# Weight slabs as two half transfers each, with half slots given back one by one, in a hybrid decoder layer on eight cores

## The diff under test

Each half slab now has a transfer, a slot and a semaphore of its own. The ring has 18 half slots and 24 from slab 43 on, in the same memory. A half slot is loaded anew when DVE has read the half slab in it. The weights are laid out anew in DRAM, on the host, so that each half slab of 128 x 1024 float32 is contiguous; a partition's row in one transfer is 4 KB instead of 8 KB. The arithmetic and the order of work on every engine are the same.

```diff
-    for i in range(N_SLABS):
-        if i == MORE_FROM:
-            free[0:0] = [(RAW + n, None) for n in range(MORE)]
+    for h in range(2 * N_SLABS):
+        if h == 2 * MORE_FROM:
+            free[0:0] = [(2 * RAW + n, None) for n in range(2 * MORE)]
...
-        raw = sb("raw", [P, RAW, SLAB])
+        raw = sb("raw", [P, 2 * RAW, HALF_SLAB])
...
-            def load(i):
-
-                if RAW_BEFORE[i] is not None:
-                    sp.wait_ge(low_done, 2 * (RAW_BEFORE[i] + 1))
-                if i == MORE_FROM:
-                    sp.wait_ge(s["used"], 2 * (end("i1")))
-                sp.dma_start(raw_of(i), weights[i]).then_inc(raw_in[RAW_SLOT[i]], 16)
+            def load(h):
+
+                if RAW_BEFORE[h] is not None:
+                    sp.wait_ge(low_done, RAW_BEFORE[h] + 1)
+                if h == 2 * MORE_FROM:
+                    sp.wait_ge(s["used"], 2 * end("i1"))
+                sp.dma_start(raw_of(h), weights[h]).then_inc(raw_in[RAW_SLOT[h]], 16)
...
             def high(i):
 
-                act.wait_ge(raw_in[RAW_SLOT[i]], 16 * RAW_COUNT[i])
                 for n in range(2):
                     h = 2 * i + n
                     if h >= WH:
                         act.wait_ge(s["high_used"], h - WH + 1)
                         act.wait_ge(low_done, h - WH + 1)
-                    nc.scalar.activation(wh[:, h % WH, :], raw_of(i)[:, HALVES[n]], ACT.Copy).then_inc(high_done, 2)
+                    act.wait_ge(raw_in[RAW_SLOT[h]], 16 * RAW_COUNT[h])
+                    nc.scalar.activation(wh[:, h % WH, :], raw_of(h), ACT.Copy).then_inc(high_done, 2)
...
-                    tt(wl[:, h % WL, :], raw_of(i)[:, HALVES[n]], wh[:, h % WH, :].bitcast(F32), ALU.subtract).then_inc(low_done, 1)
+                    tt(wl[:, h % WL, :], raw_of(h), wh[:, h % WH, :].bitcast(F32), ALU.subtract).then_inc(low_done, 1)
...
-    return np.ascontiguousarray(np.concatenate(out))
+    return np.ascontiguousarray(np.concatenate(out).reshape(-1, P, 2, HALF_SLAB).transpose(0, 2, 1, 3).reshape(-1, P, HALF_SLAB))
```

More of the change, by code:

```diff
@@ L115 @@
 HALF_SLAB = SLAB // 2
-HALVES = (slice(0, HALF_SLAB), slice(HALF_SLAB, SLAB))
 HALF = AH // 2
@@ L126, in raw_slots @@
 def raw_slots():
-    free, slots, before, count, uses = [(i, None) for i in range(RAW)], [], [], [], {}
-    for i in range(N_SLABS):
-        if i == MORE_FROM:
-            free[0:0] = [(RAW + n, None) for n in range(MORE)]
+    free, slots, before, count, uses = [(i, None) for i in range(2 * RAW)], [], [], [], {}
+    for h in range(2 * N_SLABS):
+        if h == 2 * MORE_FROM:
+            free[0:0] = [(2 * RAW + n, None) for n in range(2 * MORE)]
         slot, last = free.pop(0)
-        while i >= UNTIL.get(slot, N_SLABS):
+        while h >= 2 * UNTIL.get(slot // 2, N_SLABS):
             slot, last = free.pop(0)
@@ L136, in raw_slots @@
         before.append(last)
-        uses[slot] = uses.get(slot, 0) + (i > 0)
+        uses[slot] = uses.get(slot, 0) + 1
         count.append(uses[slot])
-        free.append((slot, i))
+        free.append((slot, h))
     return slots, before, count
@@ L240, in sb, with raw_of @@
             return ctx.enter_context(nc.sbuf_tensor(name, shape, dt))
-        raw = sb("raw", [P, RAW, SLAB])
-        def raw_of(i):
-            slot = RAW_SLOT[i]
-            return raw[:, slot, :] if slot < RAW else raw_more[:, slot - RAW, :]
+        raw = sb("raw", [P, 2 * RAW, HALF_SLAB])
+        def raw_of(h):
+            slot = RAW_SLOT[h]
+            return raw[:, slot, :] if slot < 2 * RAW else raw_more[:, slot - 2 * RAW, :]
         wh = sb("wh", [P, WH, HALF_SLAB], F32R)
         wl = sb("wl", [P, WL, HALF_SLAB], F32R)
-        with nc.sbuf_tensor("raw_more", [P, MORE, SLAB], F32) as raw_more:
+        with nc.sbuf_tensor("raw_more", [P, 2 * MORE, HALF_SLAB], F32) as raw_more:
             pass
@@ L358, in layer_kernel @@
         s = {n: ctx.enter_context(nc.semaphore(n)) for n in names}
-        raw_in = [ctx.enter_context(nc.semaphore(f"raw_in{i}")) for i in range(RAW + MORE)]
-        first_in = [ctx.enter_context(nc.semaphore(f"first_in{n}")) for n in range(2)]
+        raw_in = [ctx.enter_context(nc.semaphore(f"raw_in{i}")) for i in range(2 * (RAW + MORE))]
         high_done = ctx.enter_context(nc.semaphore("high_done"))
@@ L386, in load_x @@
                 sp.dma_start(reg_h[:, 3 * t + half, :], (x_a, x_b)[t][half]).then_inc(x_in[2 * half + t], 16)
-            def load(i):
-                if RAW_BEFORE[i] is not None:
-                    sp.wait_ge(low_done, 2 * (RAW_BEFORE[i] + 1))
-                if i == MORE_FROM:
-                    sp.wait_ge(s["used"], 2 * (end("i1")))
-                sp.dma_start(raw_of(i), weights[i]).then_inc(raw_in[RAW_SLOT[i]], 16)
-            def load_first(n):
-                sp.dma_start(raw[:, 0, HALVES[n]], weights[0][:, HALVES[n]]).then_inc(first_in[n], 16)
+            def load(h):
[4 more added lines that the diff above has]
+                sp.dma_start(raw_of(h), weights[h]).then_inc(raw_in[RAW_SLOT[h]], 16)
             def bias_part(k, part):
@@ L416, in _ @@
             load_x(0, 0)
-            load_first(0)
+            load(0)
             load_x(0, 1)
-            load_first(1)
             load(1)
+            load(2)
+            load(3)
             load_x(1, 0)
@@ L423, in _ @@
             for i in range(2, N_SLABS):
-                load(i)
+                load(2 * i)
+                load(2 * i + 1)
                 if i == 8:
@@ L537, in first_part @@
             def first_part(k):
-                cols = slice(BLK * k, BLK * k + BLK)
-                act.wait_ge(first_in[k // 2], 16)
-                nc.scalar.activation(wh[:, k // 2, BLK * (k % 2):BLK * (k % 2) + BLK], raw[:, 0, cols], ACT.Copy).then_inc(high_done, 1)
+                cols = slice(BLK * (k % 2), BLK * (k % 2) + BLK)
+                act.wait_ge(raw_in[RAW_SLOT[k // 2]], 16)
+                nc.scalar.activation(wh[:, k // 2, cols], raw_of(k // 2)[:, cols], ACT.Copy).then_inc(high_done, 1)
             def high(i):
-                act.wait_ge(raw_in[RAW_SLOT[i]], 16 * RAW_COUNT[i])
                 for n in range(2):
```

## What the kernel has to compute

```python
u = rms_norm(x, norm_g) @ w_in                       # 2048 x 5632
qa, fa, ia, ga, qb, kb, vb = jnp.split(u, SPLIT_POINTS, axis=-1)
oa, st_p = hgrn2_scan(qa, lf, ka, va, s0)            # 8 heads, state 128x128
ob = swa_prompt(qb, kb, vb, attn_sinks[l], bias_p, mask_p)   # 16 heads, window 128
x = x + jnp.concatenate([oa, ob], axis=-1) @ w_out[l]        # 2048 x 2048
h = rms_norm(x, g)
x = x + (jax.nn.silu(h @ wg) * (h @ wu)) @ wd        # 2048 x 5632, twice, and 5632 x 2048
```

## Where the time went without the edit

| | before |
|---|---|
| time, median of 3 runs | 668.23 us (667.89 to 668.55) |
| the profiled execution | 672.8 us; its slowest core, 7, has a span of 670.6 us |
| spans of the 8 cores | 655.4 to 670.6 us |
| busy on core 7 | PE 582.8 us (87%), DVE 566.6 us (84%), ACT 475.0 us (71%) |
| DMA | 211.01 MB in 34926 packets, 315 GB/s over the span; 10400 packets are under 8 KB |
| slab loads on the SP queue | 191 of 1024 KB, 23.8 us (ring of 9) and 21.6 us (the added slots) from issue to landing |
| ACT copy of a half slab | 1052 ns (384 half slabs in all) |
| DVE subtraction of a half slab | 1218 ns |
| chain that ended last | PE 37%, DMA 33%, DVE 15%, ACT 7%, issue 7% |

### Profiler output for the unedited kernel

The page is one execution under the profiler, slowest core; times in us unless marked ns, Lnnn a source line. Parts: engine busy times, 40 slices in busy tenths (PEclk is TensorE's granted clock), DMA queues, the critical chain, the costliest instruction groups (busy, mean ns, idle before and its releaser), DMA issues.

```text
span 670.6 us, 7320 instructions; the slowest of 8 cores (655.4 to 670.6 us)
## 1 busy us (share of the span) xinstructions
PE 582.8 (87%) x2323; PEld 358.9 (54%) x2323; DVE 566.6 (84%) x631; ACT 475.0 (71%) x577; POOL 19.8 (3%) x37
## 2 busy tenths in 40 slices
PE   7999999999998868887898988888887799788786
PEld 6888676787655635544565544443333354333332
DVE  4876977686789958999999999998888887777787
ACT  4736974678677547788777789877767766676665
POOL 1201000001000000000000000000000000000000
PEclk9889888999798988899889899999999989999999
DMA  8999999769599998999999999999999999999995
GB/s 254 328 333 324 253 301 320 246 243 273 189 316 324 340 340 287 324 328 335 349 324 326 325 328 340 344 342 342 331 336 346 344 340 329 332 340 348 346 344 171
DMA packets 34926, 211.01 MB, mean 315 GB/s; under 512 B 7422, under 2 KB 8126, under 8 KB 10400
## 3 DMA queue, kind: packets, MB, share of 16 engines
q1 hardware_dynamic: 31304, 205.13, 91.3%
q0 software_dynamic: 3584, 5.42, 3.3%
HBM read 208.53 MB, written 2.90 MB: 315 GB/s over the span
## 4 chain that ended last, share of the span: by engine, by line
PE 37%; DMA 33%; DVE 15%; ACT 7%; issue 7%; ACTq 0%; SPq 0%; DVEq 0%
DMA raw<-in_weights 32%; DVE wl L827 12%; PE bank L1223 12%; ACT wh L550 6%; PE bank L1229 6%; PE bank L1242 5%; PE bank L1237 5%; DMA reg_h<-in_x_b 1%; PE bank L1300 1%; PE bank L1252 1%; PE bank L1459 1%; PE bank L1259 1%; ACT parts L563 1%; PE bank L1268 1%; PE bank L1421 1%
## 5 line engine op out<-in xcount | busy, mean ns | idle before, releaser
L827 DVE TENSOR_TENSOR wl<-raw,wh 128x1024 fp32r<-128x1024 f32 x328 | 384.3, 1218 | 74.7 <-ACT wh L550 46.1
L550 ACT ACTIVATE wh<-raw 128x1024 fp32r<-128x1024 f32 x326 | 328.1, 1052 | 128.0 <-issue 56.3
L1242 PE MATMUL bank<-wl,own_s 128*104 128x512 f32 x448 | 148.2, 426 | 38.6 <-DVE wl L827 37.8
L1237 PE MATMUL bank<-wh,own_s 128*104 128x512 f32 x448 | 135.0, 417 | 5.8 <-ACT wh L550 5.3
L1242 PEld LDWEIGHTS bank<-wl,own_s 128*104 128x104 f32 x448 | 70.2, 175 | 101.7 <-DVE wl L827 85.5
L1237 PEld LDWEIGHTS bank<-wh,own_s 128*104 128x104 f32 x448 | 73.2, 174 | 46.3 <-ACT wh L550 20.6
L1223 PE MATMUL bank<-wh,reg_x 128*128 128x512 f32 (+1 forms) x320 | 84.3, 420 | 1.9 <-DVE reg_x L839 1.9
L1223 PEld LDWEIGHTS bank<-wh,reg_x 128*128 128x128 f32 (+1 forms) x320 | 63.3, 199 | 18.9 <-DVE reg_x L839 2.3
L827 DVE TENSOR_TENSOR wl<-raw_more,wh 128x1024 fp32r<-128x1024 f32 x56 | 65.5, 1217 | 6.1 <-ACT wh L550 5.2
L1259 PE MATMUL bank<-wl,reg_x 128*104 128x512 f32 x176 | 58.4, 427 | 12.2 <-DVE wl L827 11.9
L1252 PE MATMUL bank<-wh,reg_x 128*104 128x512 f32 x176 | 59.4, 437 | 9.3 <-ACT wh L550 7.6
(11 more groups left out here) (267 smaller groups left out, 360.7 us busy)
## 6 DMA issues: line engine op xcount, KB each, us to landing
raw<-in_weights SPq DMA_DIRECT2D x163, 1024.0 KB, 23.8
raw_more<-in_weights SPq DMA_DIRECT2D x28, 1024.0 KB, 21.6
reg_h<-in_x_a SPq DMA_DIRECT2D x2, 512.0 KB, 9.2
raw<-in_weights SPq DMA_DIRECT2D x2, 512.0 KB, 9.1
reg_h<-in_x_b SPq DMA_DIRECT2D x2, 512.0 KB, 12.0
reg_s<-in_state_in POOLq DMA_DIRECT2D x2, 512.0 KB, 18.3
sample_state<-reg_s POOLq DMA_DIRECT2D x2, 512.0 KB, 10.6
reg_l<-lb_rows POOLq DMA_DIRECT2D x1, 512.0 KB, 11.0
```

The costliest lines, as they stand in the source:

```text
L550: nc.scalar.activation(wh[:, h % WH, :], raw_of(i)[:, HALVES[n]], ACT.Copy).then_inc(high_done, 2)
L827: tt(wl[:, h % WL, :], raw_of(i)[:, HALVES[n]], wh[:, h % WH, :].bitcast(F32), ALU.subtract).then_inc(low_done, 1)
L1237: ins = mm(bank[b][0:STAT, :], own_s[:, slot[4 * q + k], :], high_of(i, k), start=(q == 0 and k == 0), stop=False)
L1242: ins = mm(bank[b][0:STAT, :], own_s[:, slot[4 * q + k], :], low_of(i, k), start=False, stop=(q == 3 and k == 3))
```

## A guess before measuring

PE was taken to bound 110 to 160 us, the full ring to hold loads from 160 to 220, and the weight stream to set the pace later. 668.2 - 1.0 - 1.3 = 665.9, predicted as 666.0 us, range 661.5 to 673.0.

## On the chip

Change in run time: +1.6%.

The changed kernel took 679.14 us (median) beside 668.23 us for the kernel before on the same chip: a ratio of 1.0157, 95% interval 1.0139 to 1.0176. On a second chip the ratio was 1.0158 (1.0127 to 1.019). The profiled execution took 678.97 us, 6.2 us more than the 672.8 us of the profiled one of before; the difference of the medians, 10.9 us, is the measure. Its slowest core is 6, with a span of 676.8 us, and the cores lie between 670.3 and 676.8 us. Medians here are over all executions of a kernel, and ratios leave out those in which a die ran slower at a lower granted clock.

A forecast was written before the change was run, and what follows sets the result against it.

The forecast's parts named there:

- the likeliest cost is small, since bytes are the same: Whole kernel: the change was expected to cost little because it moves the same bytes; no time was put on it.
- the sum, 668.2 - 1.0 - 1.3 us: Whole kernel: time before, less 1.0 us for loads running ahead and 1.3 us at the end, giving 665.9 us.
- The last half slab need not queue behind another on ACT and DVE: Kernel end: with halves landing 1.54 us apart, the last is ready at 665.0 instead of 666.35 us, 1.3 us less.
- Loads run up to half a slab further ahead where the ring is full: Last full-ring stretch: returning halves gives loads a lead the stream keeps to the end, about 1 us, at most 1.5.
- The premise that loads wait for slots: From 160 to 220 us: the ring is full, DMA share 0.89, and loads wait for DVE to return slots.
- Issuing is no limit: SP queue: seven loads in 6.53 us are 0.93 us each, under the 1.54 us of a half slab.
- The strongest way to the other side: Some 390 us set by the stream: transfers 1.5% slower, costing 5.9 us, total 671.8 us; chance of slower 0.26.
- The other pause that the prediction built on: From 110 to 160 us: PE busy all the time, DMA engines only 0.77 of it; no gain of its own.

## Review

### Why the prediction was wrong

The prediction was 666.0 us in a range of 661.5 to 673.0 us; it came out at 679.14 us, slower instead of faster.

**The main cause: rows of 4 KB make every DMA engine slower, and from 270 us on the stream of weights sets the pace.** The step that failed is "the likeliest cost is small, since bytes are the same": the sum, 668.2 - 1.0 - 1.3 us, has no term for what shorter rows cost the transfers. In the trace an 8 KB packet has a median of 309 ns and a 4 KB packet one of 159 ns; a 4-byte completion packet takes 9 ns. These three fit 150 ns for each 4 KB and 9 ns for each packet. A slab of 1.0486 MB took 1.0486 MB / 337.6 GB/s = 3106 ns before, and each of the 16 engines eight packets of 8 KB in that time. Eight packets more are 72 ns, 2.3%, and one completion more is 9 ns, 0.3%. That makes 3187 ns, or 329 GB/s, and 328 to 331 GB/s were measured on all eight cores. The kernel before with rows of 4 KB alone, its transfers and slots as they were, took 1.0141 (1.0119 to 1.0162) of its time at 328 to 330 GB/s, against 1.0157 for the whole change. Twice the transfers on top of that, with half slots given back in pairs, took 1.0119 (1.0086 to 1.0153) on the same chip, at 328 to 333 GB/s. So the number of transfers was not the cause, and neither was the new layout: reading the half slabs from the old one left the rate at 326 to 331 GB/s and took 1.0216 (1.019 to 1.0241).

On this the Trainium skill, DMA: Bandwidth & Descriptors, section "Why small descriptors are slow (HBM only)", names a fixed overhead of about 3 cycles for a packet. The trace agrees that there is a fixed part, but shows more of it: 3 beats of 32 bytes at 150 ns for 4096 bytes would be 3.5 ns (an estimate from that page and the trace's 150 ns), and 9 ns were measured. The Specifications table of the same page of the Trainium skill takes 512 B as enough for line rate; here rows of 4 KB still moved 2.5% less than rows of 8 KB (329.1 against 337.6 GB/s).

**What it cost in time.** Averages over the eight cores of the two profiled executions give the sum:

- The mean engine was done with the last transfer of weights at 659.7 us instead of 652.7 us: 7.0 us more. The slower rate alone does this. By 270 us the cores had 82.4 MB, and 81.6 MB before; the other 128.7 MB take 391 us at 329.1 GB/s, and before it was 129.5 MB at 337.6 GB/s, 384 us.
- The slowest of the 16 engines was 7.0 us behind the mean one, and 2.6 us before: 4.4 us more. With rows of 4 KB alone it was 4.5 us behind. On core 6 the weights came at 128, 55 and 25 GB/s from 660 to 670 us, with a DMA share of 0.31, 0.14 and 0.06, the last of them one engine of 16.
- From the last landing to the end it took 6.8 us instead of 7.9 us: 1.1 us less.

That is 7.0 + 4.4 - 1.1 = 10.3 us, which is what the mean span grew, 663.2 to 673.5 us. The medians of the time grew by 10.9 us, and on the second chip the mean span of the cores by 10.7 us. The split is less sure than the sum. In the profiled execution before, cores 6 and 7 were granted clocks of 0.953 and 0.944 (the others at least 0.962) and had only 79.7 and 78.9 MB by 270 us, where the others had 81.0 to 83.3 MB. On cores 0 to 3, with clocks of 0.964 to 0.980 in both executions, the same three terms are 10.2 + 4.6 - 1.1 = 13.7 us, so the close fit of 10.3 us is in part luck.

Why single engines fall behind so far was not settled: giving the half slots back in pairs narrowed the spread of a transfer's landings from 12 us to between 4 and 9 us on five of eight cores, but on one chip its time was 1.0142 (1.0105 to 1.0179) of the kernel before, beside 1.0158 (1.0127 to 1.019) for the whole change, no difference that can be measured.

**The two gains, point by point.**

- *The last half slab need not queue behind another on ACT and DVE, 1.3 us.* This held: the five profiled runs whose engines began on a half slab when it had landed needed 6.7 or 6.8 us on average from the last landing to the end, and the three that waited for a whole slab 7.9 us. That is 1.1 us. The size was nearly right and the term was lost in a cost ten times as large.
- *Loads run up to half a slab further ahead where the ring is full, 1.0 us.* This was not seen. A lead of 1 us is some 0.33 MB more by 270 us, but cores 0 to 3 had 82.3 MB on average then, and 82.7 MB before. On one chip the eight cores had 82.3 MB with half slots given back one by one and 82.4 MB in pairs. The premise that loads wait for slots held all through before the change: every load from 270 to 620 us went out 0.03 us after DVE had given its slot back. After the change it held only in part. From 220 to 270 us, the last stretch with a full ring, 10 to 76% of the loads, by core, still went out within 0.3 us of their slot. From 270 us on a half slot had been free for 9.5 to 11.7 us (medians by core) when its load went out, as SP was held for 1244 ns (median over the kernel) in issuing a load instead of 328 ns. A load took 19.1 us from issue to landing, at 1.59 us a half slab 12 of the 18 to 24 half slots, so six slabs in flight; before, 26.7 us at 3.11 us were 8.6 slabs. There a slot that comes free 1 to 1.5 us sooner brings no load forward. What the queue limits was not isolated, nor why the full ring from 220 to 270 us gave no lead.
- *Issuing is no limit.* For the rate it isn't: a DMA share of 1.00 says so. But from 270 us on it kept the loads from running ahead, as the free half slots show, and the prediction took 0.93 us from loads near the start without asking why they took longer than the 328 ns of one in the middle.

**The strongest way to the other side was the right one,** 4 KB rows and twice as many completions, and was priced too low. The prediction took 1.5% over 390 us, 5.9 us; it was 2.6%, nearly all of it from the rows, and the lag of single engines came on top. Until 270 us a slower stream cost little, as expected of a stretch that PE sets: cores 0 to 3 were 0.4 MB behind by then, about 1 us (an estimate from 329 GB/s). The pause of the DMA engines from 160 to 270 us, a share of 0.85 to 0.94 on the eight cores, was filled (0.94 to 1.01). The other pause that the prediction built on, a share of 0.77 from 110 to 160 us, was that of core 7 at a PE clock of 0.92; six of the eight cores had 0.98 to 1.00 there before the change, so it was no property of the kernel.

### What to carry to other kernels

Where the DMA share is 1.00, the length of a transfer's rows is part of the price: count the packets of one engine, not only the bytes, and read the cost of one from the trace's own packets of two sizes before you halve the rows. A finer ring is worth little if the queue ahead of it is already held: compare the start of each load with the moment at which its slot came free, and the in-flight amount (issue to landing, divided by the spacing of landings) with the slots. Read a stretch on several cores before you build on it, as the slowest core can have a clock of its own. Half transfers saved one half slab of work at the very end, so that is the place for them, if anywhere.

### What the runs showed of the hardware that was not expected

- Each DMA packet cost about 9 ns beside its bytes: medians of 159 ns for 4 KB and 309 ns for 8 KB, and 9 ns for a 4-byte completion.
- Two transfers of 64 partitions each in place of one of 128, rows and bytes the same, moved 235 to 251 GB/s from 270 to 640 us instead of 337, and an 8 KB packet took 565 ns instead of 309. The Trainium skill, SBUF — State Buffer, section "Door 1: The DMA port swizzle (why `[64,N]` ≈ `[32,N]`)", says that partitions 0 to 63 reach only 8 of the 16 ports on the memory's DMA side; the trace agrees in direction, and what the halves would do in another split was not tried.
- The queue took fewer bytes when a transfer was cut up. With rows of 8 KB in whole transfers the slots were the limit, at 8.6 slabs in flight. With rows of 4 KB in whole transfers about 7.1 slabs were in flight (22.8 us from issue to landing at 3.19 us) and with half transfers 6, while slots lay free for a median of 4.8 to 5.6 us and of 9.5 to 11.7 us. SP was held for 328, 2578 and 1244 ns (medians) in one issue. What the limit counts was not isolated.
- The 16 engines of a core did not keep step. The last one landed its share of a transfer 2.3 to 4.8 us after the first before the change, and 10.6 to 12.5 us on seven of eight cores after it (3.5 us on the eighth), and at the end of the kernel the last engines worked alone.
